# Two of eight fp32 row blocks of an expert product as three fp16 products, in a one-core decoder trunk

**Profile.** One profiled execution on the slowest core, in us unless ns is written; L12 is line 12 of the kernel. 1 busy time (PEld: TensorE's weight loads), 2 busy tenths in 40 slices (PEclk: granted clock), 3 DMA queues, 4 the chain that ended last, 5 costly groups with the idle time before them and its releaser, 6 DMA issues.

```text
span 660.6 us, 12964 instructions
## 1 busy us (share of the span) xinstructions
PE 646.2 (98%) x5172; PEld 472.6 (72%) x5172; DVE 470.8 (71%) x874; ACT 346.8 (53%) x608; POOL 86.1 (13%) x123
## 2 busy tenths in 40 slices
PE   9999999999999999999999999999999999999995
PEld 7788888888887745546368888888888874554633
DVE  7968677587573586776799785876758558667666
ACT  6665443553462545546485646444554445565644
POOL 4140110110212000000021401112011300000001
PEclk9999999999999899999999999999999999999998
DMA  8648849567360099999963498594964309999971
GB/s 318 218 158 328 313 130 410 189 260 240 109 194 30 13 389 408 409 409 408 384 226 107 150 358 311 179 413 144 338 203 161 97 0 369 409 409 409 408 289 65
DMA packets 48400, 171.14 MB, mean 259 GB/s; under 512 B 5456, under 2 KB 6736, under 8 KB 48336
## 3 DMA queue, kind: packets, MB, share of 16 engines
q1 hardware_dynamic: 48336, 170.26, 69.5%
HBM read 169.19 MB, written 1.05 MB: 258 GB/s over the span
## 4 chain that ended last, share of the span: by engine, by line
PE 88%; DVE 5%; DMA 3%; SPq 2%; issue 1%; ACT 1%; DVEq 0%
PE acc L1739 17%; PE acc L1740 16%; PE acc L1741 16%; PE acc L1997 15%; PE num L1830 3%; PE acc L1974 3%; DMA raw<-moe_w 2%; PE num L1974 2%; PE b_s L1917 2%; PE b_t L1917 2%; SPq L628 1%; PE b_s L2099 1%; PE num L1739 1%; DVE x_parts L1158 1%; PE num L1740 1%; PE num L1741 1%
## 5 line engine op out<-in xcount | busy, mean ns | idle before, releaser
L1739 PE MATMUL acc<-x_parts,w_hi 128*128 128x272 f16 (+2 forms) x856 | 236.8, 277 | 0.5 <-ACT sig_m L877 0.4
L1741 PE MATMUL acc<-x_parts,w_lo 128*128 128x272 f16 (+2 forms) x856 | 236.6, 276 | 0.0
L1740 PE MATMUL acc<-x_parts,w_hi 128*128 128x272 f16 (+2 forms) x856 | 236.6, 276 | 0.0
L1131 DVE SCALAR_TENSOR_TENSOR w_lo<-raw,w_hi 128x1024 f16<-128x1024 f32 x124 | 151.4, 1226 | 29.4 <-ACT w_hi L810 29.3
L810 ACT ACTIVATE w_hi<-raw 128x1024 f16<-128x1024 f32 x124 | 126.5, 1049 | 31.5 <-DMA raw<-dense_w 31.3
L1997 PE MATMUL acc<-m_raw,x_parts 128*64 128x512 f32 x512 | 113.8, 596 | 1.6 <-issue 1.6
L1739 PEld LDWEIGHTS acc<-x_parts,w_hi 128*128 128x128 f16 x856 | 83.7, 98 | 15.5 <-issue 1.3
L1741 PEld LDWEIGHTS acc<-x_parts,w_lo 128*128 128x128 f16 x856 | 83.8, 98 | 13.1
L1740 PEld LDWEIGHTS acc<-x_parts,w_hi 128*128 128x128 f16 x856 | 83.8, 98 | 13.0
L1997 PEld LDWEIGHTS acc<-m_raw,x_parts 128*64 128x64 f32 x512 | 36.5, 137 | 66.5 <-issue 66.0
L753 POOL TENSOR_TENSOR norm_buf<-norm_buf 128x272 f32<-128x272 f32 (+1 forms) x12 | 9.9, 826 | 254.0 <-ACT norm_buf L830 252.7
(11 more groups left out here) (323 smaller groups left out, 986.6 us busy)
## 6 DMA issues: line engine op xcount, KB each, us to landing
m_raw<-moe_w SPq DMA_DIRECT2D x160, 512.0 KB, 11.3
raw<-dense_w SPq DMA_DIRECT2D x124, 512.0 KB, 4.6
raw<-moe_w SPq DMA_DIRECT2D x32, 512.0 KB, 15.5
m_raw<-dense_w SPq DMA_DIRECT2D x3, 512.0 KB, 12.2
h_t<-h_in SPq DMA_DIRECT2D x4, 272.0 KB, 4.7
out_t<-norm_buf SPq DMA_DIRECT2D x3, 256.0 KB, 2.7
raw<-dense_w SPq DMA_DIRECT2D x2, 256.0 KB, 5.3
prm_all<-params SPq DMA_DIRECT2D x2, 146.5 KB, 4.2
```

The source lines that it names most:

```text
L1131: dve.scalar_tensor_tensor(lo, raw_at(l, n), W_SCALE, hi, ALU.mult, ALU.subtract).then_inc(lo_done, 1)
L1739: pe.matmul(dst, hi, rhi, start=first, stop=False)
L1740: pe.matmul(dst, hi, rlo, start=False, stop=False)
L1741: return pe.matmul(dst, lo, rhi, start=False, stop=last)
```

**Timings so far.**

- median of 3 runs: 660.58 us (660.25 to 661.22)
- profiled execution, its own time: 662.28 us
- its span: 660.6 us
- PE busy: 646.2 us (98%)
- DVE busy: 470.8 us (71%)
- ACT busy: 346.8 us (53%)
- gate and up products in fp32, line 1997: 113.8 us of PE, 512 records
- DMA rate, slices 34 to 39 of 40 (the second layer's experts): 369, 409, 409, 409, 408, 289 GB/s
- expert stages: about 227 to 341 us and 542 to 651 us of the span

**Reference program.**

```python
def hier_moe(h, w_group, b_group, w_router, b_router, w_gate, w_up, w_down):
    t = h.reshape(-1, D)
    gl = (t @ w_group) + b_group
    g_val, g_idx = lax.top_k(jax.nn.softmax(gl, axis=-1), 1)
    el = ((t @ w_router) + b_router).reshape(-1, N_GROUPS, EXP_PER_GROUP)
    el_sel = jnp.take_along_axis(el, g_idx[:, :, None], axis=1)[:, 0]
    top_v, top_i = lax.top_k(el_sel, TOP_K)
    w = jax.nn.softmax(top_v, axis=-1) * g_val
    eid = g_idx * EXP_PER_GROUP + top_i
    gate = jnp.sum(jax.nn.one_hot(eid, N_EXPERTS) * w[..., None], axis=1)
    hid = jax.nn.silu(jnp.einsum('nd,edf->nef', t, w_gate)) * jnp.einsum('nd,edf->nef', t, w_up)
    hid = hid * gate[:, :, None]
    return jnp.einsum('nef,efd->nd', hid, w_down).reshape(Bsz, L, D)

def reference(x, ...):
    h = jnp.concatenate([meta, x], axis=1)
    for l in range(2):
        h = h + hybrid_mixer(rmsnorm(h, norm_mix[l]), ...)
        h = h + hier_moe(rmsnorm(h, norm_ffn[l]), ...)
    return rmsnorm(h, norm_final)[:, 16:]
```

**Modification.**

- In the second pair of each quad, the last two of the eight row blocks (the last `kp`) are computed from fp16 parts: x high times w high, x low times w high, x high times w low. The weights are scaled by 32 and the slots by 1/32. ACT makes the two high weight parts and two high slot parts per quad, DVE the four low parts; both do so before the gating of the first pair. The high weight parts take a ring buffer, and the low ones lie in place in the weight tile.
- In the first quad of a layer the gather of the last four row blocks goes part by part into other PSUM banks and waits for each low part by itself.
- `keep_clock(7)` ahead of the routing product becomes `keep_clock(0)` in the first layer and `keep_clock(2)` in the second; 3, 2 and 1 of them stand between the last transposes instead.
- In the last quad PE reads its registers after the third `kp` of the first pair, and the second pair's down weights are split after the first pair's hidden units; some other waits and one load of the next layer are moved.

```diff
@@ ScalarE
             def take_gathered(l, qd, side, banks=None):
                 for kp in (2 * side, 2 * side + 1):
                     act.wait_ge(gathered, qd * KP + kp + 1)
                     bank = (banks or [b_s, b_t])[kp % 2]
+                    cols = 4 * SLOTS if kp < KP - 1 else 2 * SLOTS
                     for j in range(2):
                         k = 2 * kp + j
-                        ins = act.activation(xg[:, k, :], bank[:, j * 4 * SLOTS:(j + 1) * 4 * SLOTS], ACT.Copy,
+                        ins = act.activation(xg[:, k, 0:cols], bank[:, j * 4 * SLOTS:j * 4 * SLOTS + cols], ACT.Copy,
                                              scale=prm(l, C_FFN + k, C_FFN + k + 1))
+                    if kp == KP - 1:
+                        for j in range(2):
+                            ins = act.activation(x_pair(0, j), pair_ps(qd, j), ACT.Copy, scale=gain_parts[:, l, j:j + 1])
                     ins.then_inc(xg_ready, 1)
+            def split_gu(qd, e):
+                i = GU_TILES - 2 + e
+                act.wait_ge(gu_landed[1][i], (qd + 1) * 16)
+                if qd % QUADS:
+                    act.wait_ge(gu_done, qd * 2 * KP)
...
+                act.activation(gu_parts(e)[0], gu_slot(1, i), ACT.Copy, scale=GU_SCALE).then_inc(gu_hi_ready, 1)
...
                         if p == 0:
                             for i in range(DOWN):
                                 split_down(qd, 0, i)
+                            for e in range(2):
+                                split_gu(qd, e)
                         act.wait_ge(gu_done, (pr + 1) * KP)
                         act.wait_ge(slot_gate_ready, (qd + 1) * 2)
                         act.activation(sg[:, p, :], acc[p][:, 0:D_EXPERT], ACT.Sigmoid, scale=slot_gate[:, p, 1:2])\
                            .then_inc(sg_ready, 1)
-                        if p == 0:
+                        if p == 0 and q + 1 < QUADS:
                             for i in range(FT):
                                 split_down(qd, 1, i)
...
                         if p == 0:
-                            for i in range(FT, 2 * FT):
+                            for i in range(FT if q + 1 < QUADS else 0, 2 * FT):
                                 split_down(qd, 1, i)
@@ VectorE
                     for i in range(DOWN):
                         split_down(qd, 0, i)
+                    dve.wait_ge(xg_ready, (qd + 1) * KP)
+                    for j in range(2):
+                        dve.scalar_tensor_tensor(x_pair(1, j), pair_ps(qd, j), gain_parts[:, l, j:j + 1], x_pair(0, j),
+                                                 ALU.mult, ALU.subtract).then_inc(gu_split, 1)
+                    for e in range(2):
+                        hi, lo = gu_parts(e)
+                        dve.wait_ge(gu_hi_ready, qd * 2 + e + 1)
+                        dve.scalar_tensor_tensor(lo, gu_slot(1, GU_TILES - 2 + e), GU_SCALE, hi, ALU.mult, ALU.subtract)\
+                           .then_inc(gu_split, 1)
                     for p in range(2):
                         pr = qd * 2 + p
...
-                        if p == 0:
+                        if p == 0 and q + 1 < QUADS:
                             for i in range(FT):
                                 split_down(qd, 1, i)
-                        else:
+                        elif p == 1:
                             split_down(qd, 1, DOWN - 1)
@@ TensorE
+            def gather_rest(l):
+                n_tiles = len(TILE_AT[l])
+                high, low = token_parts(l)
+                pe.wait_ge(xn_hi_ready, tiles_before(l + 1) * len(PIECES))
+                for i, (part, t) in enumerate(high + low):
+                    if i >= len(high):
+                        pe.wait_ge(xn_lo_ready, tiles_before(l) * len(PIECES) + n_tiles + i - len(high) + 1)
+                    for k in range(KT // 2, KT):
+                        mm = pe.matmul(num[:, k // 2 % 2, k % 2 * 4 * SLOTS:(k % 2 + 1) * 4 * SLOTS],
+                                       part[:, t, k * P:(k + 1) * P], pick[:, t, :], start=(i == 0 and k % 2 == 0),
+                                       stop=(i == len(high + low) - 1), skip_group_check=True)
+                        if i == len(high + low) - 1 and k % 2:
+                            mm.then_inc(gathered, 1)
+            def gate_up_parts(qd):
+                pe.wait_ge(gu_split, (qd + 1) * 4)
+                products = [(0, 0), (1, 0), (0, 1)]
+                for j in range(2):
+                    for x, w in products:
+                        for e in range(2):
+                            mm = pe.matmul(acc[1][e * SLOTS:(e + 1) * SLOTS, :],
+                                           x_pair(x, j)[:, e * SLOTS:(e + 1) * SLOTS],
+                                           gu_parts(e)[w][:, j * 512:(j + 1) * 512],
+                                           start=False, stop=(j == 1 and w == 1))
+                return mm
...
-                keep_clock(7)
+                keep_clock(2 * (TT - n_tiles))
                 pe.wait_ge(sel_ready, l + 1)
...
-                pe.wait_ge(xn_lo_ready, tiles_before(l + 1) * len(PIECES))
-                gather(l * QUADS, 1)
+                gather_rest(l)
                 for q in range(QUADS):
                     qd = l * QUADS + q
-                    if q + 1 == QUADS:
-                        pe.wait_ge(rounds_ready, OPEN + l + 1)
-                        first, last = rounds_at_value(pe, l), rounds_at_value(pe, l + 1)
...
+                            if p == 1 and kp == KP - 1:
+                                gate_up_parts(qd).then_inc(gu_done, 1)
+                                continue
                             for e in range(2):
                                 pe.wait_ge(gu_landed[p][kp * 2 + e], (qd + 1) * 16)
                             gate_up(p, kp).then_inc(gu_done, 1)
+                            if q + 1 == QUADS and p == 0 and kp == KP // 2:
+                                pe.wait_ge(rounds_ready, OPEN + l + 1)
+                                first, last = rounds_at_value(pe, l), rounds_at_value(pe, l + 1)
```

More of the change, by code:

```diff
@@ L195 @@
 SPILL_TILES = GU_TILES * 2 + 2 * 2 * FT
+GU_SCALE = 32.0
 class Chain:
@@ L338, in build @@
         ident_h = sb("ident_h", [P, P], F16)
+        gain_parts = sb("gain_parts", [P, DEPTH, 2])
         limits = sb("limits", [P, ROUNDS])
@@ L372, in build, with x_pair, gu_parts @@
             .rearrange("p (k s) -> p k s", k=KT)
+        def x_pair(part, j):
+            return xg[:, KT - 2 + j, 2 * SLOTS:4 * SLOTS].bitcast(F16)[:, part * 2 * SLOTS:(part + 1) * 2 * SLOTS]
+        def gu_parts(e):
+            hi = raw[:, RING - 1, :].bitcast(F16)[:, e * D:(e + 1) * D]
+            lo = gu_slot(1, GU_TILES - 2 + e).bitcast(F16)[:, 0:D]
+            return hi, lo
         sg = sig_m[:, :, :].rearrange("p a t -> p (a t)")[:, 0:2 * D_EXPERT].rearrange("p (a f) -> p a f", a=2)
@@ L432, in build @@
         gu_done = sem("gu_done")
+        gu_hi_ready = sem("gu_hi_ready")
+        gu_split = sem("gu_split")
         down_done = sem("down_done")
@@ L570, in build, with pair_ps @@
         ms_ps = b_t[:, 0:T]
+        def pair_ps(qd, j):
+            bank = b_t if qd % QUADS else num[:, 1, :]
+            return bank[:, j * 4 * SLOTS + 2 * SLOTS:(j + 1) * 4 * SLOTS]
         arg_ps = [b_s, b_t, num[:, 1, :], num[:, 2, :]]
@@ L578, in build @@
         PARTS_DONE = 6
+        PREP = 6
         N_PADDED = 9 + ROUNDS + 1 + 1
@@ L616, in load_dense @@
                     sp.wait_ge(lo_done, l * DENSE)
+                    sp.wait_ge(gu_done, l * QUADS * 2 * KP)
                 sp.dma_start(raw[:, slot, :], dense_w[l, n]).then_inc(raw_landed[slot], 16)
@@ L688, in _ @@
                 if l + 1 < DEPTH:
-                    for n in range(RING - 2):
+                    for n in (1, 2, 3, 0, 4):
                         load_dense(l + 1, n)
@@ L905, in take_gathered @@
                     bank = (banks or [b_s, b_t])[kp % 2]
+                    cols = 4 * SLOTS if kp < KP - 1 else 2 * SLOTS
                     for j in range(2):
                         k = 2 * kp + j
-                        ins = act.activation(xg[:, k, :], bank[:, j * 4 * SLOTS:(j + 1) * 4 * SLOTS], ACT.Copy,
+                        ins = act.activation(xg[:, k, 0:cols], bank[:, j * 4 * SLOTS:j * 4 * SLOTS + cols], ACT.Copy,
                                              scale=prm(l, C_FFN + k, C_FFN + k + 1))
+                    if kp == KP - 1:
+                        for j in range(2):
+                            ins = act.activation(x_pair(0, j), pair_ps(qd, j), ACT.Copy, scale=gain_parts[:, l, j:j + 1])
                     ins.then_inc(xg_ready, 1)
+            def split_gu(qd, e):
[3 more added lines that the diff above has]
+                    act.wait_ge(gu_done, qd * 2 * KP)
+                else:
+                    l = qd // QUADS
+                    act.wait_ge(lo_done, l * DENSE + max(n for n in range(DENSE) if raw_slot(n) == RING - 1) + 1)
```

(28 more changed lines are left out.)

**Predicted.** PE was taken to bound the expert stages, with layer 1's weight transfers ending just in time. Layer 0 (-2.0 + 2.3 - 2.2 + about 1 = -0.9) and layer 1 (+2.3) gave +1.4 us: 662.0 us, between 657.0 and 665.0.

**After the run.** The edit cost 0.54% of the run time.

The changed kernel took 664.22 us (median, 662.94 to 666.80), the kernel before 660.79 us (660.25 to 662.72): 3.4 us more, a ratio of 1.0054 (95% interval 1.0041 to 1.0067).

The account below looks back on a forecast made before the run.

Parts of the forecast that it names:

- the work removed: Expert quads: 12 new fp16 products (1.30 us) replace two fp32 row blocks (1.79 us), gaining 0.49 us a quad, 3.9 over eight.
- the wait in the first quad: Each layer's first quad: about 3 us of new DVE parts delay the first pair's gating; PE waits about 2.3 us.
- what that wait costs: First quad, both layers: PE's wait of about 2.3 us counted as the loss, against 0.49 us a quad gained.
- the last quad of layer 1: Sigmoid stands behind a weight tile landing at about 635.9; turn at 639.2 instead of 636.48, replacing PE's earlier wins or losses.
- the sum: Both layers added: layer 0 -0.9 us, layer 1 +2.3 us, together +1.4 us, giving 662.0 us.
- the sentence it rests on: Layer 1's last quad: the later turn costs about 2.2 us after the faster product.
- gather and registers: Layer 0: first gather and last quad's register reads give about 1 us each, dummy products a few tenths; summed as -2.2.
- the later down parts of the last quad: Layer 0's last quad: splitting the second pair's down weights later costs about 1 us.
- The way to the other side: DVE and ACT fit the parts in without holding PE; only removed work counts, 657 us; faster by over 0.2%: chance 0.3.

**Why the prediction was right on the side and too small in size.**

The forecast was slower by 1.4 us, 662.0 us; measured were 664.22 us, 3.4 us slower.

A quad is four experts, done in two pairs; the turn is TensorE's transposition of a pair's gated hidden units, which it can't start before VectorE has gated them.

**The main cause.** The fp16 product is cheaper for TensorE, but its parts are made by VectorE and ScalarE, ahead of a turn that TensorE waits for, and in two places of a layer there is no room for them: in the first quad VectorE is full, in the last quad the parts stand behind the landing of the last weights. With the whole change but the fp16 product the kernel took 658.39 us; with the fp16 product in the middle quads alone 657.91 us, in the last quads too 661.29 us, in all 664.22 us. So it costs 3.4 us in the last quads and 2.9 us in the first ones, against at most half a microsecond gained in the middle. By the traces the last quads' cost is mostly layer 1's, whose experts took 2.5 us more, and the first quads' layer 0's, 3.2 us more.

**Right in the middle quads: the work removed.** The estimate was 0.49 us a quad from the pace of other fp16 products. A middle quad went from 28.74 to 28.32 us and from 27.49 to 27.07, 0.42 us. Timed, the four middle quads gave 0.5 us against 658.39 us, inside the intervals of both runs. That they keep their gain was right for the changed kernel and not in general: with the product in the middle quads alone, layer 1's third quad waited 0.95 us behind its weights and took 28.06 us, more than in fp32. And the gain was counted in the last quads too, where there was none: in layer 0 the stretch from the last quad's first product to its second pair's down product took 18.25 us, and 17.86 us with the product left in fp32.

**Right: the wait in the first quad.** About 3 us of new VectorE work ahead of the gating, and so a wait of 2.3 us on TensorE, was the forecast; the work pushed the gating back by 2.8 us and TensorE waited 2.15 us.

**Failed: what that wait costs.** The step took the wait as the whole loss and left a net 1.8 us for a first quad; it lost 3.5 us in each layer. In layer 0 about 1.4 us of that is the clock: after a rest of 2.15 us TensorE's granted clock was 0.63 over the next 4 us, and eight fp32 records took 3.48 us instead of half of 3.58. With nine dummy products in the wait they took 1.94 us. The other 2.1 us are VectorE's (1.7 and 1.8 us in layer 1, by the run with the dummies): neither the dummies nor moving the gating ahead of the parts brought layer 0's first quad below 31.61 us (29.48 before). With the gating moved VectorE worked without a gap from 228.27 to 243.04 us and held TensorE at the turn of the second pair, by 2.38 us. What the first quad of layer 0 lacks in both orders tried is VectorE time up to that turn; I had looked at the first turn only. Moving the gating forward in all quads even lost 1.7 us in each middle quad of layer 0, where the parts cost nothing ahead of it. How often the clock falls there is not known: the medians with the dummies (664.39 us) and with the gating moved in the first quads (663.87 us) can't be told from 664.22 us.

**Right in the mechanism, in part by luck in the number: the last quad of layer 1.** The turn was forecast at 639.2 us, behind a weight tile landing at 635.9, and came at 639.04, behind two landings (ScalarE began the parts at 634.41 and 635.67). But the layer's experts had begun 1.1 us earlier than before, so counted from there the tile came 94.6 us in and not 93.7. That the landing replaces what TensorE won or lost earlier was borne out for the most part: with 28.07, 29.26, 29.84 and 31.55 us in layer 1's first quad, the last quad's turn came 96.8, 97.2, 97.3 and 98.0 us after the layer's first product, and 93.5 us with no fp16 product. So 1.1 of the 3.5 us lost in the first quad are left at the turn. The layer's experts went from 101.66 to 104.62 us, 3.0 us more where 2.3 were forecast (the sum has 2.3, the sentence it rests on 2.2).

**Right for gather and registers, missed ahead of the logits: the rest of the change.** It was put at some 2.2 us in layer 0, and the later down parts of the last quad at 1 us against it. At the same clock the new gather and dummy products gave 0.9 us (12.71 to 11.80 us from the logits to the experts), the moved register reads 0.94, and the down parts cost 1.15. Left out were 1.78 us in the changed kernel's trace ahead of the logits (1.3 to 2.4 in the seven traces with the new code). By itself the rest measured 2.5 us over the whole kernel; its pieces were not timed one by one. The way to the other side, 657 us, counted the fp16 product's 3.9 us and left these 2.2 out; with them it would have been 654.5.

**Luck in the trace.** The down product of layer 0's last quad came 0.83 us earlier, where 0.9 us were forecast. It came so by 1.78 us not forecast and by 1.4 us of clock that the traced execution of the kernel before had lost in its routing and the changed kernel's had not; these offset the losses above. The traces differ by 1.8 us; with that 1.4 us taken out it is 3.2 us, close to the 3.4 us of the medians. A sum made from the rows of that one execution, 1.5 us above its kernel's median, starts too high.

**What to carry to other kernels.**

Before handing TensorE's work to fp16 parts, count the other engines' work up to every point where TensorE takes a result of theirs, stage by stage: a middle quad with slack says nothing of the first or the last, and if moving work only moves the wait to the next such point, the engine is full. In an engine's in-order program a wait for a late transfer holds all that stands behind it, here a sigmoid that started 9.9 us after its quad's first product instead of 7.1. Where the landing of the last tiles sets the end, most of the time won earlier in that stage is spent waiting. And look for stretches of low clock in both traces before taking their difference: here one stretch was worth 1.4 us in a loss of 3.4.

**What the runs showed of the hardware that was not expected.**

- A rest of 2.15 us on TensorE was followed by a granted clock of 0.63 over 4 us (0.57 over 554 to 558 us in layer 1), and cost 1.5 us of length in eight fp32 records. "TensorE: Matmul & The Clock Gate" of the Trainium skill names such oscillation in its section "HAM oscillation — how this bites in real kernels", for kernels that wait for transfers; here the wait was for VectorE, and the trace shows the same fall.
- The length of the rest did not decide it. Behind a wait of 2.38 us for the second turn the clock fell to 0.58 over 4 us in one trace and stayed at 1.00 in another, with the same edits in that quad. Behind one of 3.57 us in layer 1's last quad it fell to 0.57; behind 2.79 and 3.29 us at the same place of two other kernels it stayed at 1.00.
- In the routing of layer 0 the clock ran at 0.57 from 216 to 220 us in the profiled execution of the kernel before, with TensorE busy all of the 4 us, and at 1.00 in that of the changed one. With the same code, the stretch from the logits to the experts took 11.80 us in each of three traces with such a fall and 10.42 or 10.43 us in each of four without. Executions of the changed kernel ranged from 662.94 us at a mean clock of 0.996 to 666.80 us at 0.986.
